# Program edges and norm scales of a two-layer trunk: earlier first load, re-ordered first chunks, 1/rms in SBUF, the last tiles' down projections behind all up projections

## The diff under test

- The load of the first half of the k weights (`d_wk0`) is issued ahead of the branch. On the even cores the q weights and the mask are queued right behind the other half, and the loads of x and of the later weights wait for other landings than before.
- On the even cores the first chunks are re-ordered: scores of chunk 0 ahead of its values, values of chunks 1 and 2 spread over later work, unit 1's norm, gates and cumulative sums and unit 2's norm at other places.
- The first FFN's groups are 5, 6, 5 and 6 blocks (4, 6, 6 and 6 before). The up weights of its first group have a semaphore for each part and are issued, with its down weights, ahead of the sums for tile 2's norm; the loads of the second group are issued in step 1, behind block 2.
- 1/rms of a tile's norm (all but the final one) is written by ScalarE to one of two buffers in SBUF in place of the PSUM bank; the constants `cf` move into another part of SBUF for it. `tile_apply` reads it there, its calls are spread over the blocks up to the last but one of the following step, and `xn_ready` waits for the scales by a counter of VectorE's.
- In the convolution the scales stand between the product and the taps of a block (`sconv_block` becomes `sconv_product` and `sconv_taps`).
- In the last step no down projections stand between the ups: all 16 of tiles 3 and 4 follow the last up. The final norms of tiles 0 to 2 start later in their steps, and the sums of tile 3's squares, as of tile 4's, are done by TensorE (`tile_norm` with `kcs`), not by GpSimd. VectorE's adds and final scales follow the same order, with the first four adds of tile 3 inside the last block.

The diff, cut to its core:

```diff
-FFN_GROUPS = [[(0, 4), (4, 10), (10, 16), (16, 22)], [(0, 6), (6, 11), (11, 16), (16, 22)]]
+FFN_GROUPS = [[(0, 5), (5, 11), (11, 16), (16, 22)], [(0, 6), (6, 11), (11, 16), (16, 22)]]
...
-for p_, i_ in ((1, 3), (2, 5), (FINAL, 9)):
-    for k_ in range(5):
-        if i_ * 5 + k_ + 2 < NS:
-            NORM_STEP[i_ * 5 + k_ + 2] = (p_, k_)
-
-
-
-
-NORM_SUM, NORM_APPLY = {}, {}
-for s_, pk_ in [(-1, (0, 2)), *NORM_STEP.items()]:
-    if s_ == NS - 1:
-        at_, on_ = (NS - 1, 3), [(NS - 1, 4)]
-    elif s_ == NS - 2:
-        at_, on_ = (NS - 1, 0), [(NS - 1, 1), (NS - 1, 2)]
-    else:
-        nb_, nx_ = GROUPS[STEPS[s_ + 1][0]][3], s_ + 2
-        at_ = (s_ + 1, 2)
-        on_ = [(s_ + 1, j_) for j_ in range(3, nb_)] + ([(nx_, 0), (nx_, 1)] if pk_[0] != FINAL else [])
-    NORM_SUM.setdefault(at_, []).append((s_, pk_))
-    kcs_ = list(range(8)) if pk_[0] != FINAL else [1, 3, 5, 6, 7]
+
+
+NORM_SQ, NORM_SUM, NORM_APPLY, FIN_APPLY = {}, {}, {}, {}
+for p_, t_, s_ in [(0, 2, -1), (0, 3, 0), (0, 4, 1)] + [(p, k, 5 * i + k + 2) for p, i in ((1, 3), (2, 5)) for k in range(5)]:
+    if s_ >= 0:
+        nb_ = GROUPS[STEPS[s_][0]][3]
+        for j_ in range(nb_):
+            NORM_SQ.setdefault((s_, j_), []).extend((p_, t_, kc) for kc in range(j_ * KC // nb_, (j_ + 1) * KC // nb_))
+    nb_ = GROUPS[STEPS[s_ + 1][0]][3]
+    on_ = [(s_ + 1, j_) for j_ in range(3, nb_)] + [(s_ + 2, j_) for j_ in range(GROUPS[STEPS[s_ + 2][0]][3] - 1)]
+    NORM_SUM.setdefault((s_ + 1, 2), []).append((p_, t_))
     for x_, sj_ in enumerate(on_):
-        NORM_APPLY.setdefault(sj_, []).append((pk_, kcs_[x_ * len(kcs_) // len(on_):(x_ + 1) * len(kcs_) // len(on_)]))
+        NORM_APPLY.setdefault(sj_, []).append((p_, t_, list(range(x_ * KC // len(on_), (x_ + 1) * KC // len(on_)))))
+for t_ in range(3):
+    s_ = 46 + t_
+    for j_, kc_ in (((s_, 3), 0), ((s_, 4), 2), ((s_, 5), 4), ((s_ + 1, 0), 6)):
+        NORM_SQ.setdefault(j_, []).extend((FINAL, t_, kc_ + x_) for x_ in (0, 1))
+    NORM_SUM.setdefault((s_ + 1, 3), []).append((FINAL, t_))
+    for j_, kcs_ in (((s_ + 1, 4), [1]), ((s_ + 1, 5), [3]), ((s_ + 2, 0), [5, 6]), ((s_ + 2, 1), [7])):
+        NORM_APPLY.setdefault(j_, []).append((FINAL, t_, kcs_))
+    FIN_APPLY[s_ + 1] = [t_]
 
 
 def downs_after(s, j):
 
     if s == 0 or s == NS - 1:
-        return range(4 * j - 4, 4 * j) if s and j in (1, 2) else ()
+        return ()
     nb = GROUPS[STEPS[s][0]][3]
...
             d2 = bm.f(4)
             scl = bm.f(4)
+            junk = scl[:, 0:1]
...
-            nrst = bx.f(TW)
+            nr = [bx.f(TW), SC[:, late_o:late_o + TW]]
+            assert late_o + TW <= bm.o
...
             def xn_ready(q, p, k):
 
-                if norm_no[p, k] <= 1:
-                    q.wait_ge("v_XN", norm_no[p, k] + 1)
-                else:
-                    out_of_bank(q, ("NT", p, k))
+                q.wait_ge("v_XN", norm_no[p, k] + 1)
...
+                    CS(0)
                     pre_C(1)
                     for gi in range(half_gi):
                         QK(0, gi)
                 else:
                     unit_norm_sq(1)
-                    for gi in (2, 3, 0, 1):
+                    for gi in (2, 3, 0):
                         QK(1, gi)
+                    CS(0)
+                    QK(1, 1)
                     G(1)
+                if P.half == 0:
+                    KT(0)
+                    SC_(0)
                 V(0, 0)
                 V(0, 1)
-                KT(0)
-                SC_(0)
-                if P.half == 0:
-                    V(1, 0)
-                    V(1, 1)
-                else:
+                if P.half:
+                    KT(0)
+                    SC_(0)
                     OG(0, 0)
                     unit_norm(1)
                     for gi in range(1, len(BLK[0])):
                         DC(c, 0)
                         DC(c, 1)
                     if c < lead:
+                        V(1, 0)
                         KT(1)
                         SC_(1)
+                        V(1, 1)
                     elif c == lead and P.half == 0:
-                        V(2, 0)
-                        V(2, 1)
                         KT(2)
-                        for gi in range(len(BLK[0])):
+                        SC_(2)
+                        for gi in range(8):
                             OG(0, gi)
+                            if gi in (2, 5):
+                                V(2, gi // 3)
                         HT(0)
-                        CS(1)
-                        HT(1)
-                        SC_(2)
                     elif c == lead:
                         QK(1, 0)
...
                             CS(1)
-                        unit_norm(2)
+                            unit_norm(2)
                         OG(1, 0)
+                        if P.half == 0:
+                            HT(1)
+                            CS(1)
                         OG(1, 1)
                         V(c + 1, 0)
                         V(c + 1, 1)
                         KT(c + 1)
                         OG(1, 2)
                         SC_(c + 1)
+                        if P.half == 0:
+                            unit_norm(2)
...
-                        for n_, (p, t) in NORM_SUM.get((s, j), ()):
+                        for p, t in NORM_SUM.get((s, j), ()):
                             tile_norm(p, t, b=7)
-                for dc in range(3):
-                    DOWN_last(dc, 4 + dc, range(5))
-                for dc in range(3):
-                    DOWN_last(dc, 4 + dc, range(5, 6))
-                for dc in range(3, 5):
-                    DOWN_last(dc, dc - 3, range(6))
-                tile_norm(FINAL, 3, b=7)
-                for dc in range(5, KC):
-                    DOWN_last(dc, (2, 4, 5)[dc - 5], range(6))
-                tile_norm(FINAL, 4, b=3, kcs=range(KC))
+                for dc in range(KC):
+                    DOWN(NG - 1, 3, dc)
+                for dc in range(KC):
+                    DOWN(NG - 1, 4, dc, (0, 1, 2, 4, 5, 6, 0, 1)[dc])
+                    if dc < 3:
+                        tile_norm(FINAL, 3, b=7, kcs=((0, 1, 2, 3), (4, 5, 6), (7,))[dc])
+                    if dc > 4:
+                        tile_norm(FINAL, 4, b=3, kcs=((0, 1), (2, 3), (4, 5, 6, 7))[dc - 5])
...
                     n = e - a
                     b = in_bank(q, ("NT", p, k))
-                    if norm_no[p, k] <= 1:
-                        q.wait_ge("v_XN", norm_no[p, k])
-                        act(nrst[:, 0:n], banks[b][:, 0:n], AF.Ln, bias=EPS).then_inc(S["free%d" % b], 1)
+                    if p != FINAL:
+                        no = norm_no[p, k]
+                        q.wait_ge("v_XN", no if no < 3 else no - 1)
+                        if no == 3:
+                            q.wait_ge("v_d2", NCH)
+                        r = nr[no % 2 if no > 1 else 0][:, 0:n]
+                        act(r, banks[b][:, 0:n], AF.Ln, bias=EPS).then_inc(S["free%d" % b], 1)
                         out_of_bank(q, ("NT", p, k))
-                        act(nrst[:, 0:n], nrst[:, 0:n], AF.Exp, scale=-0.5).then_inc(S["a_nr"], 1)
+                        act(r, r, AF.Exp, scale=-0.5).then_inc(S["a_nr"], 1)
                         return
                     r = banks[b][:, 0:n]
                     m = q.step(act(r, r, AF.Ln, bias=EPS))
...
-                    wide = nrst if norm_no[p, k] <= 1 else banks[b]
+                    wide = banks[b] if p == FINAL else nr[norm_no[p, k] % 2 if norm_no[p, k] > 1 else 0]
                     if p == FINAL:
...
-                def sconv_block(i, k, j):
+                def sconv_product(i, k, j):
+                    n = TILES[k][1] - TILES[k][0] + 2
+                    cx = ag[blk_no[i, k, j] % 2]
+                    out_of_bank(q, ("UP", i, k, j, 1))
+                    b = in_bank(q, ("UP", i, k, j, 2))
+                    freed(b, tt(cx[:, 0:n], cx[:, 0:n], banks[b][:, 0:n], ALU.mult))
+
+                def sconv_taps(i, k, j):
                     no = TILES[k][1] - TILES[k][0]
                     n, par, blk = no + 2, blk_no[i, k, j] % 2, GROUPS[i][2] + j
...
                     freed(b, tt(X[:, dc, o0:o1], X[:, dc, o0:o1], banks[b][:, 0:o1 - o0], ALU.add))
+
+                def norm_scales(s, j):
+                    for p, t, kcs in NORM_APPLY.get((s, j), ()):
+                        if p != FINAL and KC - 1 in kcs:
+                            tile_halo(p, t)
+                        for kc in kcs:
+                            tile_apply(p, t, kc)
 
...
+                                for dc in range(2 if last else 0):
+                                    down_add(NG - 1, 3, dc)
                                 conv_taps(i, k, j, 0)
+                                for dc in range(2, 4 if last else 2):
+                                    down_add(NG - 1, 3, dc)
                                 conv_taps(i, k, j, 1)
```

(143 more changed lines are left out.)

125 lines of the change are left out of this document (52 added, 73 removed).

## What the kernel has to compute

```python
def rmsnorm(x, g):
    return x * lax.rsqrt(jnp.mean(x * x, axis=-1, keepdims=True) + EPS) * g

def conv_ffn(x, w_up, conv_w, conv_b, w_down):
    u = causal_dwconv(x @ w_up, conv_w, conv_b)          # width 3
    return (jax.nn.silu(u[..., :D_FF]) * u[..., D_FF:]) @ w_down

def short_conv_mixer(x, w_in, conv_w, conv_b, w_out):
    b, c, xin = jnp.split(x @ w_in, 3, axis=-1)
    return (b * causal_dwconv(c * xin, conv_w, conv_b)) @ w_out

for i in range(2):
    x = x + (mlstm_mixer, short_conv_mixer)[i](rmsnorm(x, mix_norms[i]), *mix_params[i])
    x = x + conv_ffn(rmsnorm(x, ffn_norms[i]), *ffn_params[i])
return rmsnorm(x, final_norm)
```

## Baseline

| | before |
|---|---|
| time, median of 3 runs (lowest to highest) | 1618.94 us (1618.6 to 1622.09) |
| the profiled execution: its own time, span of its slowest core | 1619.15 us, 1617.6 us (core 6) |
| spans of the even cores | 1613.3 to 1617.6 us |
| spans of the odd cores | 1587.2 to 1590.2 us |
| TensorE matmul (PE), busy | 1500.1 us, 93% of the span |
| VectorE (DVE) / ScalarE (ACT) / GpSimd (POOL), busy | 1166.9 / 788.1 / 422.3 us |
| the chain that ended last | PE 68%, DVE 14%, issue 7%, ACT 7%, DMA 2% |

### Its profile

The page is one execution under the profiler, slowest core; times in us unless marked ns, Lnnn a source line. Parts: engine busy times, 40 slices in busy tenths (PEclk is TensorE's granted clock), DMA queues, the critical chain, the costliest instruction groups (busy, mean ns, idle before and its releaser), DMA issues.

```text
span 1617.6 us, 28882 instructions; the slowest of 8 cores (1587.2 to 1617.6 us)
## 1 busy us (share of the span) xinstructions
PE 1500.1 (93%) x9237; PEld 876.0 (54%) x9253; DVE 1166.9 (72%) x2154; ACT 788.1 (49%) x1461; POOL 422.3 (26%) x440
## 2 busy tenths in 40 slices
PE   2779999988999999999999999998999999999984
PEld 1457777764455555555554555544555555555541
DVE  1356767677987777777786876678887787787764
ACT  1375766656444444444663322336544444444665
POOL 1000213125222222223443100224322222222454
PEclk9889999999999999999999999999999999999996
DMA  8930000136006007006004303301400404100024
GB/s 144 189 105 2 2 2 1 29 52 117 1 1 118 1 1 118 1 1 105 1 1 62 44 1 55 64 1 21 79 1 15 84 2 86 33 1 1 1 63 151
DMA packets 49563, 71.03 MB, mean 44 GB/s; under 512 B 1280, under 2 KB 39680, under 8 KB 49408
## 3 DMA queue, kind: packets, MB, share of 16 engines
q0 software_dynamic: 35056, 51.42, 19.8%
q1 hardware_dynamic: 14352, 17.69, 4.0%
HBM read 111.92 MB, written 8.60 MB: 75 GB/s over the span
## 4 chain that ended last, share of the span: by engine, by line
PE 68%; DVE 14%; issue 7%; ACT 7%; DMA 2%; POOL 1%; DVEq 0%; ACTq 0%; POOLq 0%
PE B L660 39%; PE B L690 18%; PE B L479 6%; DVE SC L1299 6%; ACT SC L872 4%; DVE CX L1299 3%; PE B L550 3%; DVE X L1291 2%; DMA RA<-l_w_in 2%; DVE SC L1291 1%; ACT RA L872 1%; ACT L872 1%; DVE CX L1291 1%; ACT B L872 1%; POOL SC L1757 0%
## 5 line engine op out<-in xcount | busy, mean ns | idle before, releaser
L660 PE MATMUL B<-CX,RA 128*128 128x423 bf16 (+1 forms) x4480 | 844.1, 345 | 7.0 <-DVE X L1291 3.6
L1299 DVE SCALAR_TENSOR_TENSOR SC<-B,vecs,SC 128x421 f32<-128x421 f32 (+1 forms) x880 | 569.0, 655 | 213.5 <-ACT SC L872 155.4
L660 PEld LDWEIGHTS B<-CX,RA 128*128 128x128 bf16 x4480 | 440.8, 99 | 378.4 <-issue 22.7
L1757 POOL TENSOR_TENSOR SC<-SC 128x421 bf16<-128x421 bf16 (+7 forms) x353 | 350.4, 998 | 808.5 <-DVE SC L1299 611.3
L872 ACT ACTIVATE SC<-B,vecs 128x421 f32<-128x421 f32 (+1 forms) x440 | 303.4, 700 | 367.7 <-PE B L660 367.1
L690 PE MATMUL B<-SC,RA 128*128 128x421 bf16 (+1 forms) x2032 | 396.7, 344 | 19.5 <-DVE X L1291 9.0
L690 PEld LDWEIGHTS B<-SC,RA 128*128 128x128 bf16 x2032 | 198.1, 98 | 187.5 <-issue 27.8
L1291 DVE TENSOR_TENSOR X<-X,B 128x421 f32<-128x421 f32 (+3 forms) x436 | 239.3, 589 | 21.1 <-PE B L479 10.7
L872 ACT ACTIVATE SC<-SC 128x421 bf16<-128x421 f32 (+6 forms) x353 | 177.8, 505 | 117.2 <-DVE SC L1299 86.2
L479 PE MATMUL B<-CX,RA 128*128 128x256 bf16 (+1 forms) x1280 | 160.1, 282 | 13.7 <-DMA RA<-l_w_in 6.6
L479 PEld LDWEIGHTS B<-CX,RA 128*128 128x128 bf16 x1280 | 125.6, 100 | 37.8 <-issue 16.5
(11 more groups left out here) (98 smaller groups left out, 629.0 us busy)
## 6 DMA issues: line engine op xcount, KB each, us to landing
RA<-l_w_up POOLq DMA_DIRECT2D x10, 1536.0 KB, 16.5
RA<-l_w_down POOLq DMA_DIRECT2D x5, 1536.0 KB, 26.0
RA<-l_w_in POOLq DMA_DIRECT2D x7, 1024.0 KB, 13.6
X<-xm SPq DMA_DIRECT2D x7, 1024.0 KB, 17.6
RA<-l_w_up POOLq DMA_DIRECT2D x4, 1280.0 KB, 15.7
RA<-l_w_in POOLq DMA_DIRECT2D x2, 2048.0 KB, 30.5
y<-X SPq DMA_DIRECT2D x2, 1684.0 KB, 10.4
RA<-l_w_down POOLq DMA_DIRECT2D x2, 1280.0 KB, 24.1
```

Of the source, the lines that this page charges most:

```text
L660: m = h.matmul(banks[b][:, 0:n], lhsT=w[:, kc, j * 128:(j + 1) * 128], rhs=XN[k][:, kc, 0:n], start=kc == 0, stop=kc == KC - 1)
L1299: return h.scalar_tensor_tensor(out=out, in0=in0, scalar=scalar, in1=in1, op0=op0, op1=op1)
L1757: return h.tensor_tensor(out=out, in0=in0, in1=in1, op=op)
```

## Forecast, written ahead of the run

Even cores set the time, with TensorE 93% busy, so only its idle time and low clock could be won. End 18 + start 4.5 + middle 4, about 26 us, took 1618.9 to 1592 us, range 1581 to 1604.

## On the chip

The kernel now needs 2.7% less time.

| | before | after |
|---|---|---|
| time, median of 4 runs (lowest to highest) | 1620.51 us (1618.6 to 1622.48) | 1577.26 us (1573.57 to 1710.42) |
| ratio after / before | | 0.9725, 95% interval 0.9689 to 0.9762 |
| profiled execution: time, span of the slowest core | 1619.15, 1617.6 us | 1573.57, 1572.0 us (core 2) |
| spans of the even cores / of the odd cores | 1613 to 1618 / 1587 to 1590 us | 1568 to 1572 / 1559 to 1562 us |

The kernel is 2.75% faster, some 44 us. The forecast was 1592 us, 1581 at the lowest, so the direction held and the size did not.

A forecast was written before the change was run, and what follows sets the result against it.

The forecast's parts named there:

- The end: Last 83 us: all ups ahead of all 16 downs removes TensorE's waits and restores clock; 18 us gained.
- 19.0 us of waits: Last 83 us: TensorE waits 10.4 us for GpSimd's gated blocks, 5.2 for unemptied banks, 3.4 for a final norm's sums.
- 3 us of clock: 1580 to 1600 us: 9.55 us of TensorE work at granted clock 0.66 would take 6.3 us at full clock.
- some 4 us of new waits: End: VectorE queues adds, last taps and two tiles' scales together, three tiles written within some 25 us; 4 us put back.
- The start: Up to the first projection: half the first weight load goes ahead of the branch; 4 to 5 us, summed as 4.5.
- nothing sure: Start, even cores: no sure gain counted for the new order of the first chunks.
- the one row on the load: Start: first weight load issued at 9.69 us; first projection at 29.70 us after waiting 4.82 us for that weight.
- The middle: Gaps at 360-380 and 1000-1300 us: wider first group, earlier weights, 1/rms outside banks, spread scales recover about 4 us.
- the forecast's own slow case: Whole kernel: re-ordered first chunks wait for later weights, SBUF scales keep VectorE behind every step; 1625 us, slower chance 0.03.

## Looking back

### Why the prediction of 1592 us was too slow

**The outcome and its cause.** The kernel takes 0.9725 of the time of before (0.9689 to 0.9762), about 1576 us. TensorE lost less idle time and less clock in three places, by means of the even cores, which set the time: 18.3 us in the last step, 17.1 us ahead of the first up projection, and 8.3 us in the first three steps of the convolution; the rest nets to 1.4 us. The prediction counted 18, 4.5 and 4 (for the whole middle), 26 in all, and 45 came.

**The end, 18 us forecast, 18.3 measured: right.** The reasoning was that with all ups ahead of all downs the gated blocks and the norm's sum have the fourth tile's downs to be ready in, which takes away 19.0 us of waits, gives back 3 us of clock and costs some 4 us of new waits. The waits for GpSimd, 10.4 and 3.4 us, went to nothing, the remaining waits in the last 72 us are 6.9 us, and the stage is 18.3 us shorter: TensorE is idle for 13.7 us less (15 forecast) and busy for 4.6 us less with its clock higher (3 forecast). With the last step alone put back as before it was 16.5 us longer, the 10.4 and 3.4 us were back to a tenth, and the granted clock in a stretch of 20 us was down to 0.68 (0.66 before).

**The start, 4.5 us forecast, 17.1 measured: the failed step.** The prediction put all of the start's gain on the load ahead of the branch and "nothing sure" on the new order. It was the other way round. The 17.1 us are 1.6 us up to the first projection, 12.5 us from there to the first scores of chunk 3, and 3.0 us behind them. With the old order of chunks alone put back the first up projection came 13.2 us later, 11.2 us of it behind the first projection. With the old releases of the loads as well it came 17.1 us later. That this equals the time of before is chance: the first chunks were then 3.1 us slower than before, since the early load did harm beside the old releases, and the last unit was 3.2 us faster. With only the first load put behind the branch the first up came 2.8 us later, no more than the cores scatter, and the whole time did not show it. Counted from the first projection to the first scores of chunk 3, the change took TensorE's idle time from 23.6 to 14.8 us and its busy time from 65.6 to 62.0 us, as its mean granted clock rose from 0.85 to 0.92. The trace of before showed where such a gain could come from: in the first 140 us TensorE waited 6.6 us for masked scores, 4.7 us for transposes of heads whose input stood behind VectorE's output gates, and 1.5 us for the cumulative sum, and it worked at a granted clock of 0.74 from 40 to 60 us and of 0.91 to 0.92 up to 100. The forecast took its term from the one row on the load and did not sum the waits of the stretch. Full DMA queues (a busy share of 1.04 to 1.05 from 20 to 80 us) are no proof that the stretch is bound by them: with the same loads and the same full queues (1.05 and 1.06 from 40 to 80 us), the new order alone gave 11 us.

The load ahead of the branch moved the first weight transfer from 9.69 to 1.57 us, yet the first projection only from 29.70 to 27.87 us on the slowest cores, and from 26.5 to 24.9 us as the mean of the even cores. The reason is that x then shares the transfers: TensorE's first sums of squares moved from 13.01 to 16.95 us, and with the load behind the branch again they began at 12.1 to 13.5 us. The size of this gain is not settled, as kernels with the same first loads differ by 5 us in these means.

Of the 17.1 us, 3.2 lie not at the first chunks but at the last unit (the last two chunks, which share their projections; from the scores of chunk 15 to the first up, 20.0 us before and 16.8 after), and no experiment undid them. In the traces the first four scales of VectorE there take 4.76 us before, beside GpSimd's sums, and 2.36 us after, where GpSimd rests because its sums for tile 2 stand behind the loads. That reading fits but was not tested alone.

**The middle, 4 us forecast, 9.7 measured, 8.3 of them in one place: missed in kind.** The prediction took its 4 us from general gaps (4.5 us from 360 to 380 us, 9.1 us from 1000 to 1300 us), and the second of these stayed (8.9 us after; up to its last step the second FFN took 454.8 us before and 456.4 after). What counted was one line of the diff that keeps the down projections off a bank which the convolution's ups use, when the two kinds of step meet. Before, it cost two waits of 2.01 us, and behind each 24 matmuls took 5.94 and 6.14 us instead of 4.46. With that line alone put back, the first three steps took 7.9 us more and nothing else changed.

**1/rms in SBUF and the spread scales: a cost and its cure, near zero together.** The forecast counted them among the things that recover the gaps. With the scales put back at their old blocks, but 1/rms still in SBUF, the kernel lost 15.1 us, and in the second FFN, where groups and blocks are then those of before, it is 7.3 us slower than before (462.1 against 454.8 us up to the last step). TensorE is idle there for 14.5 us, against 6.9 us before. The same scale takes 647 ns on average with 1/rms in a PSUM bank and 865 ns with it in SBUF. The extra time is nearly all in those that overlap a GpSimd operation (1029 ns on average with 1/rms in SBUF, 636 to 652 ns with it in the bank); the others take 642 to 658 ns in SBUF too. That is the mechanism of the forecast's own slow case ("the scales from SBUF keep VectorE behind in every step"): it is real, and the spread takes nearly all of it away; with both parts the second FFN is 1.6 us slower than before. No run has the spread with 1/rms still in the bank. By the program that is hardly to be had, since the one bank has to be free again before the next tile's sum, but it was not tried. The spread also gave the 1.4 us at the end of the convolution: with the old blocks those steps took 163.7 us, as before, and 162.3 us otherwise.

The Trainium skill ("Advanced Engine Details and Errata", section "GPSIMD Details") says that GpSimd shares a read and a write interface with VectorE and conflicts with VectorE instructions that have two SBUF inputs. The traces agree: the scale slows down beside GpSimd when its third operand is in SBUF (two tensors from there, 1029 ns on average), and with that operand in PSUM it stays at 647 ns.

### What to carry to other kernels

Price a re-ordered stretch by all of its waits and its clock, not by the one row that the change names first: between the first projection and chunk 3, TensorE's idle time fell by 8.8 us and its busy time by 3.6 us with the higher clock, though the DMA queues were full. Look for PSUM banks with two users where two kinds of step meet; two waits of 2.01 us there also cost 3.2 us of clock in the matmuls behind them. Before a broadcast operand of VectorE moves from PSUM to SBUF, check whether GpSimd works at the same time, and if it must move, spread its readers.

### What the runs showed of the hardware

- Around two waits of TensorE of 2.01 us each, amid dense matmuls, the granted clock of 6 us was 0.77 and 0.76, and 24 matmuls behind them took 5.94 and 6.14 us in place of 4.46. It did not happen each time: with the bank line put back, 24 matmuls behind a wait of 2.19 us took 4.46 us, while behind a wait of 3.28 us 6 matmuls took 2.26 us in place of 1.23. So a wait of 2.0 to 2.2 us cost between 2.2 and 3.7 us in all. This may be why that run's cores differ (78.9 to 83.4 us).
- VectorE's scale of 128 x 421 with both its f32 tensors in SBUF took 0.64 to 0.66 us alone, and 0.64 to 1.42 us (1.03 on average) where a GpSimd operation overlapped it; with one of them in PSUM it took 0.64 to 0.65 us in both cases.
- The first projection of an even core began between 22.2 and 35.2 us in kernels whose first loads are the same, and the first up of those with the same order of chunks moved with it: it came 301 to 305 us later on every core.
